# Old state product ahead of the last key tile, and the own block's causal mask added by VectorE

**Trace summary.** How to read it: one execution, slowest core, us unless ns; L and a number is a source line. 1 busy time by engine, 2 the same in 40 slices (tenths; PEclk the granted TensorE clock), 3 DMA queues, 4 the chain that set the end, 5 groups by cost and what they waited for, 6 DMA issues and landing times.

```text
span 826.2 us, 13317 instructions; the slowest of 8 cores (774.4 to 826.2 us)
## 1 busy us (share of the span) xinstructions
PE 811.5 (98%) x5669; PEld 799.8 (97%) x5669; DVE 331.8 (40%) x698; ACT 206.0 (25%) x412; POOL 86.2 (10%) x101
## 2 busy tenths in 40 slices
PE   8999999979999999999999999999999999999997
PEld 8999999969999999999999999999999999999996
DVE  4754404033588443142454446545443333221101
ACT  5711101002323112211344334334324111110000
POOL 0353313130000003000111011011020000000000
PEclk9888888888999988888888999999999998888887
DMA  8871323246220673175011110210456988666640
GB/s 244 269 204 51 104 93 98 90 137 207 82 86 31 221 245 115 52 229 179 30 55 59 54 56 19 94 55 4 161 198 207 320 279 266 239 237 232 238 149 28
DMA packets 33434, 118.05 MB, mean 143 GB/s; under 512 B 4296, under 2 KB 4872, under 8 KB 33376
## 3 DMA queue, kind: packets, MB, share of 16 engines
q1 hardware_dynamic: 30384, 109.01, 40.2%
q0 software_dynamic: 2272, 6.26, 2.2%
q10 hardware_dynamic: 720, 1.95, 0.9%
HBM read 114.76 MB, written 2.43 MB: 142 GB/s over the span
## 4 chain that ended last, share of the span: by engine, by line
PE 97%; DMA 2%; DVE 0%; ACT 0%; issue 0%; DVEq 0%
PE psum L1395 42%; PE psum L1412 22%; PE psum L1640 12%; PE psum L1563 7%; PE psum L1432 3%; DMA ring<-in_w_ret 2%; PE psum L1513 2%; PE psum L1708 2%; PE psum L1697 2%; PE psum L1690 1%; PE psum L1646 1%; PE psum L1687 1%; PE psum L1809 0%; PE psum L1472 0%; PE psum L1573 0%; PE psum L1784 0%
## 5 line engine op out<-in xcount | busy, mean ns | idle before, releaser
L1412 PE MATMUL psum<-h,wk 128*128 128x384 f32 (+1 forms) x576 | 101.6, 340 | 0.0
L1412 PEld LDWEIGHTS psum<-h,wk 128*128 128x128 f32 x576 | 100.9, 199 | 0.3
L1640 PE MATMUL psum<-wv,h 128*128 128x256 f32 (+1 forms) x768 | 100.3, 294 | 0.0
L1640 PEld LDWEIGHTS psum<-wv,h 128*128 128x128 f32 x768 | 98.0, 201 | 0.0
L1395 PE MATMUL psum<-h_own,ring 128*128 128x136 f32 x656 | 90.2, 303 | 6.1 <-DMA ring<-in_w_ret 6.1
L1395 PEld LDWEIGHTS psum<-h_own,ring 128*128 128x128 f32 x656 | 88.4, 213 | 7.3 <-issue 6.7
L1412 PE MATMUL psum<-h,w_hi 128*128 128x384 f32 (+1 forms) x288 | 78.5, 359 | 0.0
L1412 PEld LDWEIGHTS psum<-h,w_hi 128*128 128x128 f32 x288 | 58.1, 219 | 0.2
L1412 PE MATMUL psum<-h,w_lo 128*128 128x384 f32 (+1 forms) x144 | 51.4, 357 | 0.0
L1395 PE MATMUL psum<-u,late 128*128 128x136 f32 x288 | 40.9, 313 | 0.0
L1563 PE MATMUL psum<-s_hi,hf_hi 128*128 128x384 f32 (+1 forms) x128 | 40.5, 317 | 0.0
(11 more groups left out here) (283 smaller groups left out, 1245.5 us busy)
## 6 DMA issues: line engine op xcount, KB each, us to landing
ring<-in_w_common SPq DMA_DIRECT2D x71, 512.0 KB, 4.5
ring<-in_w_ret SPq DMA_DIRECT2D x66, 512.0 KB, 4.7
late<-in_w_common SPq DMA_DIRECT2D x54, 512.0 KB, 4.7
x<-in_x_t SPq DMA_DIRECT2D x7, 544.0 KB, 11.4
hf<-in_x_rows SPq DMA_DIRECT2D x6, 576.0 KB, 3.8
table<-in_table POOLq DMA_DIRECT2D x4, 512.0 KB, 4.2
hf<-in_x_rows ACTq DMA_DIRECT2D x2, 576.0 KB, 6.7
ring<-in_w_ret SPq DMA_DIRECT2D x4, 256.0 KB, 10.0
```

What stands on the lines that cost most here:

```text
L1412: last = mm(out, a[:, c, :], mem["h"][:, b, c, t0:t0 + w], start=(c == 0 and m == 0), stop=(c == DC - 1 and m == 2))
L1640: last = mm(bank(b, n), mem["h"][:, k, c, t * P:(t + 1) * P], mem["wv"][:, a, c, 0:n], start=(c == 0 and m == 0), stop=(c == DC - 1 and m ...
```

**Old kernel.**

| | before |
|---|---|
| median of 3 runs | 831.54 us (827.19 to 875.62) |
| the profiled execution's own time | 828.06 us |
| its span, slowest core (core 2) | 826.2 us |
| cores, spans | 774.4 to 826.2 us |
| mean granted clock, die 0 / die 1 | 0.892 / 0.929 |
| PE busy | 811.5 us (98%) |
| DVE busy | 331.8 us (40%) |
| ACT busy | 206.0 us (25%) |

**Computes.**

```python
# branch A: forgetting attention, 16 heads x 64
s = einsum(q, k) * scale + (cum_logf[q] - cum_logf[k])
s = where(kpos <= qpos, s, -inf)                 # causal
o_a = softmax(s) @ v
# branch B: retention, 4 heads, key 256, value 512, chunks of 64
s = einsum(q, k) * decay
o = s @ v + (q * q_dec) @ state                  # sample: state_ret, the old state
new_state = exp(lg * l) * state + (k * k_dec).T @ v
# both: gates, w_branch, w_out, residual, squared-ReLU MLP, final norm
merged = sigmoid(ga) * (o_a @ w_a) + sigmoid(gb) * (silu(g) * norm(o) @ w_b)
x = x + merged @ w_out; x = x + relu(rms(x) @ w_up)**2 @ w_down
```

**Modification.**

`old_state()` is called ahead of `keys(i + 1, 1)` for the third head, on the tensor engine, and the copy of its result ahead of `products(i + 1)` on VectorE. The scaling of `tab_s` goes ahead of that of `kd_cols` on VectorE and no longer has a semaphore of its own. In the attention the product of an identity and the triangular mask, which added the mask to the scores in PSUM, is gone; VectorE adds the mask in place to the last 128 of 1024 columns before each row maximum. The declarations of the semaphores (`tables_scaled` out, `masked` in) are left out here.

```diff
--- before.py
+++ after.py
@@ -1000,14 +1001,13 @@
         for o in range(2 + NS, 2 * HR):
             query(o)
 
-        dve.wait_ge(rt_squared, 1)
+        dve.wait_ge(rt_squared, 2)
+        own_rt2 = mem["rt2"][0:DEC, TILES:TILES + 1]
+        nc.vector.tensor_scalar(mem["tab_s"][:], mem["tab_s"][:], own_rt2, None, ALU.mult)
         nc.vector.tensor_tensor(mem["kd_cols"][:, 0:TILES], mem["kd_cols"][:, 0:TILES], mem["rt2"][:, 0:TILES], ALU.mult)\
             .then_inc(bank_free, 1)
-        dve.wait_ge(rt_squared, 2)
-        own_rt2 = mem["rt2"][0:DEC, TILES:TILES + 1]
         nc.vector.tensor_tensor(mem["kd_cols"][0:DEC, TILES:TILES + 1], mem["kd_cols"][0:DEC, TILES:TILES + 1], own_rt2, ALU.mult)\
             .then_inc(bank_free, 1)
-        nc.vector.tensor_scalar(mem["tab_s"][:], mem["tab_s"][:], own_rt2, None, ALU.mult).then_inc(tables_scaled, 1)
 
         wait_done(dve, U_QR[-1])
         nc.vector.tensor_tensor(mem["h_own"][:], mem["h_own"][:], rs_own.unsqueeze(1).broadcast_to([P, DC, M]), ALU.mult)\
@@ -1055,7 +1055,7 @@
                 if i < HR - 2 and 2 <= o - GATES[i][0] < 4:
                     rest(2 * i + 2 + o - GATES[i][0])
 
-        dve.wait_ge(tables_scaled, 1)
+        dve.wait_ge(bank_free, B_RT + 2)
         for n in range(2):
             dve.wait_ge(c_done, n + 1)
             nc.vector.tensor_tensor(kd[:, 4 * n:4 * n + 4, :], bank(KD_BANK + n).rearrange("p (t n) -> p t n", n=P),
@@ -1068,10 +1068,10 @@
         for i in range(HR - 1):
             weigh(i)
             weigh_sample(i)
-            products(i + 1)
             if i == HR - 2:
                 wait_done(dve, U_ST[-1])
                 nc.vector.tensor_copy(mem["old_rows"][:], bank(shared(B_OLD), VW)).then_inc(bank_free, 1)
+            products(i + 1)
             gates(i)
 
         def hf_rest(f):
@@ -1275,7 +1275,11 @@
 
         for p in range(PAIRS):
             for a in range(2):
-                row_max(2 * p + a, bank(3 + 2 * a, SEQ))
+                n, own_keys = 2 * p + a, bank(3 + 2 * a, P, SEQ - P)
+                dve.wait_ge(scored, n + 1)
+                nc.vector.tensor_tensor(own_keys, own_keys, mem["tri_r"][:].bitcast(F32), ALU.add).then_inc(masked, 1)
+                dve.wait_ge(masked, n + 1)
+                row_max(n, bank(3 + 2 * a, SEQ))
             for a in range(2):
                 row_scale(2 * p + a, mem["e"][:, a, :])
             if p + 1 < PAIRS:
@@ -1539,9 +1543,9 @@
         for i in range(HR - 1):
             scores(i)
             sample_scores(i)
-            keys(i + 1, 1)
             if i == HR - 2:
                 old_state()
+            keys(i + 1, 1)
             if i == 0:
                 pe.wait_ge(own_normed, 1)
             gates(i)
@@ -1685,8 +1689,6 @@
                 for s in range(2):
                     out, keys = bank(3 + 2 * a + s), slice(s * BANK, (s + 1) * BANK)
                     mm(out, mem["q_st"][:, head, 0, :], mem["k_st"][:, a, 0, keys], start=True, stop=False)
-                    if s == 1:
-                        mm(out[:, BANK - P:BANK], mem["ident_r"][:], mem["tri_r"][:], start=False, stop=False)
                     last = mm(out, mem["q_st"][:, head, 1, :], mem["k_st"][:, a, 1, keys], start=False, stop=True)
                 last.then_inc(scored, 1)
 
```

More of the change, by code:

```diff
@@ L366, in build @@
                                                    sem("inverted"))
-    rt_moved, rt_squared, tables_scaled = sem("rt_moved"), sem("rt_squared"), sem("tables_scaled")
+    rt_moved, rt_squared = sem("rt_moved"), sem("rt_squared")
     h_rounded, h_split, own_ready, own_normed = sem("h_rounded"), sem("h_split"), sem("own_ready"), sem("own_normed")
@@ L401, in build @@
                                                            sem("pv_done"), sem("o_low"), sem("o_high"))
+    masked = sem("masked")
     ps_copied, merged_step, gated = sem("ps_copied"), sem("merged_step"), sem("gated")
```

**Effect.** New time over old: 0.9894, so faster.

The changed kernel takes 822.46 us in the median of 10 runs (818.21 to 871.24), the kernel before 831.6 us in 10 runs (827.19 to 875.62). The ratio is 0.9894, 95% interval 0.986 to 0.9927: about 9 us less, within 2%.

A forecast was written before the change was run, and what follows sets the result against it. The tensor engine, busy in 98% of the span, was taken to bound the kernel; 6.1 + 2.7 + 1.9 - 0.5 = 10.2 us off 831.5 gave 821 us, range 811 to 831.

The forecast's parts named there:

- The wait for weights: Tensor engine, gate weights around the old state: slots free about 13 us earlier, loads land under the key tile, 6.1 us go.
- The low clock behind the wait: Two gate units behind the wait: 6.40 us at granted clock 0.50 become 3.7 us, 2.7 us off if the clock stays up.
- 0.5 us given back for VectorE to empty a bank: Old state, ahead of the key tile: it now waits for VectorE to take the second score bank, about 0.5 us lost.
- The mask: Attention scores on the tensor engine: without the mask product 0.12 us less, 16 times, 1.9 us off.
- the softmax stays hidden behind the key tile: VectorE's 16 additions, some 0.4 us each, off the path; if not covered, with low clock, about 840 us; slower by over 2%: 0.03.
- an engine without the pause may be granted less: Tensor engine's clock: mean already 0.89, and without the pause less may be granted, taking from the gain; no size given.

**Why the prediction was right.**

The forecast was 821 us, with 10.2 us off; measured are 822.46 us, 9.1 us off. The main cause: the weights that follow the old state are now loaded under the last key tile. Weights go through a ring of five slots, and a slot can be loaded again only when its unit has been multiplied. Before, the four state tiles kept four of the five slots until the old state was multiplied, behind the key tile. The tensor engine then stood 5.7 to 6.2 us on one core of each pair (1.6 to 2.1 us on the other) for gate weights, which were loaded beside the two loads of the row block (576 KB each, input of the next stage). In the changed kernel no core waits for weights there.

- **The wait for weights, 6.1 us: right.** It is gone. That the slots' release does it, and not the order of the products, was shown by holding the loads back until the key tile was done, in the new order and with the new mask: 823.2 us against 824.2 us for the kernel before.
- **The low clock behind the wait, 2.7 us: right on core 2, from which it was read, and less on the other long waiters.** Two gate units behind the 6.1 us wait took 6.40 us on core 2, first at a granted clock of 0.50, the 1.2 GHz level, and at 1.00 from 192.2 us on; on cores 1, 4 and 7, behind waits of 5.7 to 6.2 us, they took 5.34 to 5.83 us. At 1.00 two units would be 3.7 us, two thirds of the 5.56 us that three took. By the Trainium skill, "TensorE: Matmul & The Clock Gate", section "What's actually happening", 1.2 GHz is the state of an idle array, and activity lifts it; the trace agrees, with 0.50 right behind the wait of core 2. After the change three units in a row take 5.56 us on core 2, and 5.6 to 6.7 us over all cores.
- **0.5 us given back for VectorE to empty a bank: right.** 0.46 us.
- **The sum of these three on core 2:** from the third head's scores to the fourth's the stretch fell by 8.61 us (35.17 to 26.56 us), where they make 6.1 + 2.7 - 0.5 = 8.3 us.
- **The mask, 1.9 us: right by the trace, open by the measured times.** From the scores to the next key tile a pair of heads took 2.08 us before and 1.86 us after, 1.8 us in all. With the mask moved to VectorE and the old state in its old place the median was 3.9 us lower, but the average of the longer cores was the same on one die and 1.8 us lower on the other. VectorE's addition takes 0.28 us (0.4 was estimated), and the softmax stays hidden behind the key tile: no transpose waits.
- **A term that the prediction named and gave no size** is "an engine without the pause may be granted less". It took 1 to 2.5 us, an estimate. On cores 0 to 3 the stretch between the scores fell by 1.5, 7.6, 8.6 and 1.6 us; with 1.8 us for the mask that makes 3.3, 9.4, 10.4 and 3.4 us. The spans fell by only 0.8, 8.0, 9.3 and 1.1 us. On cores 0 and 3 the mean granted clock fell from 0.895 to 0.892 and 0.893. That the clock accounts for all that is missing isn't shown. The close match of 9.1 us with 10.2 us owes something to this term being small on the slowest cores.
- **In mid-run the clock can hide the gain.** Between 215 and 260 us core 2 was granted 1.00 before and 0.81 after, and at 261 us it stood where it had stood before the change (the stage behind the row products began at 261.15 us before and 261.61 us after): the whole 8.6 us seemed lost. Between 260 and 620 us its clock was higher after (0.89 and 1.00 against 0.85 and 0.96), and over the span 0.892 against 0.889. The stretches before (window, its us, busy time by engine, granted clock, DMA share, GB/s):

```profile
215.00:260.00 45.00, 45.00 (x308) 45.00 (x307) 33.86 (x43) 14.19 (x18) 0.00 (x0) 1.00 0.19 62
260.00:400.00 140.00, 140.00 (x969) 137.79 (x968) 54.92 (x138) 30.81 (x59) 12.11 (x18) 0.85 0.50 162
400.00:620.00 220.00, 220.00 (x1552) 217.11 (x1552) 106.96 (x211) 83.51 (x181) 21.18 (x27) 0.96 0.21 71
```

and after:

```profile
215.00:260.00 45.00, 45.00 (x272) 45.00 (x271) 34.65 (x43) 13.37 (x15) 0.00 (x0) 0.81 0.17 54
260.00:400.00 140.00, 140.00 (x988) 136.96 (x987) 52.45 (x134) 29.74 (x59) 12.11 (x18) 0.89 0.50 162
400.00:620.00 220.00, 220.00 (x1606) 217.21 (x1605) 114.98 (x235) 88.69 (x193) 21.18 (x27) 1.00 0.24 80
```

- **What the prediction left unpriced** is why the wait was 6 us long when one load lands in 4.7 us. It named the row loads beside the weights, but gave the whole wait to the late slots. With the order and the mask of before and only the row loads asked for later (and their conversion moved behind two gates), the wait for weights fell to 0 to 1.9 us and the kernel took 808.4 us against 813.5 us on the same chip. The long wait needs both, late slots and shared bandwidth, and taking either away brings most of the time. The changed kernel, which also has the new mask, took 805.5 us on that chip.
- **It also left out that only every second core had the long wait.** On die 0 the two long cores became 8.0 and 9.3 us shorter, the two short ones 0.8 and 1.1 us; with the old state's move alone the longer core of a pair fell from 799.7 to 793.8 us on average and the shorter from 792.6 to 790.9 us. The slowest core sets the time, so the full sum counted; reading it off the slowest core was what made it right. In each pair the longer wait fell on the core that asked for the load later, by 1.8 to 2.1 us in the kernel before. It was so in all 20 pairs of the five profiled kernels that still waited for weights: the one before, the one with the new mask alone, the one with the loads held back, and the two with the row loads later. Each core's time counts from its own start, so this is a pattern and not a proof.

What stays open: the share of the mask in the time (0 to 3.9 us by the measured times), the exact price of the clock, and what the move of one scaling on VectorE does by itself.

**What to carry to other kernels.**

Where a rare product holds several slots of a ring of weights, do it ahead of a long stretch that needs none of them, so that the loads behind it run in the shade; that a tile has been loaded early is no gain while its slot stays taken. Price such a wait with the clock behind it, on the slowest core, and look at all cores: a wait that is 2 us on one and 6 us on its neighbour can come from shared bandwidth, and here a later start of another load cured most of it too. Don't judge a change by where a core stands in mid-run when the granted clock wanders; compare stretches of like clock, or the end.

**What the runs showed of the hardware.**

- A wait of 6.1 us (core 2 of the kernel before) was followed by a clock of 0.50 and two units of 6.40 us; one of 1.6 us (core 0) by two units of 3.94 us, at a granted clock of 1.00. So the longer wait cost 4.5 us of waiting and 2.5 us of slow work. Together that is 7.0 us; over the executions counted on the first chip the cores of a pair differed by 7.1 and 7.4 us on the two dies.
- The length of the wait alone didn't decide on the low clock. Core 5 of the kernel before waited 1.9 us and then had 0.50 between 182.8 and 184.6 us, two units taking 5.61 us; with the loads held back, core 1 waited 3.2 us and went on at 1.00, one unit taking 2.09 us.
- With the tensor engine busy throughout, and all eight cores at work, the granted clock stood at 0.81 in some stretches and at 1.00 in others (45 us and more at 1.00). By the Trainium skill, "TensorE: Matmul & The Clock Gate", section "Seeing it yourself", a current limit takes a die with three or more busy cores to 13/16 and holds it while the load lasts. The 0.81 agrees; that it is held doesn't: all four cores of die 0 had 1.00 between 215 and 260 us in the kernel before, and the measurement decides.
- An in-place addition of VectorE on 128x128 float32 in PSUM took 0.28 us, while the product that it replaced took 0.11 us of the tensor engine's time, between two others.
